# Projection: bias rows stored in sixteen pieces of 128 KB from SyncE, one behind the stores of each of sixteen units

### What does this kernel compute?

```python
h = rmsnorm(x, g_attn[l])
proj = h @ w_in                      # (2048 + 128 tokens) x 1024 x 2896
a_q, a_k, a_v, i_q, i_k, i_w, b_q, b_k, b_v, f_z = jnp.split(proj, offs, axis=-1)
...
bias = rel_bias[t5_bucket(sel_pos - qpos[..., None])]      # group A only
logits = einsum(q, k_sel) * HEAD_DIM ** -0.5 + bias
```

### Which lines change?

The store of `rel_t` from GpSimd, and GpSimd's wait for it, are gone. SyncE issues it instead in sixteen pieces of eight rows of `rel_t` (8 heads x 8 rows x 2 KB = 128 KB), one behind the stores of each unit from unit 0 of block 11 to unit 0 of block 14. At the end of the phase SyncE waits for all sixteen.

```diff
-        REL_AT = 10
+        REL_AT, SPREAD = 10, 8
...
+            def spread_rel(i):
+                rows = slice(i * SPREAD, (i + 1) * SPREAD)
+                sp.wait_ge(ev("rel_out"), 1)
+                sp.dma_start(d["rel_t"][rows, :].rearrange("p (h r) -> h p r", h=HA), rel.unsqueeze(1).to_broadcast([HA, SPREAD, RELW]))\
+                  .then_inc(ev("st_rel"), 16)
+
...
                 if step[0] == "unit":
                     store(step[1], step[2])
+                    after = unit_no[step[1], step[2]] - unit_no[REL_AT + 1, 0]
+                    if 0 <= after < P // SPREAD:
+                        spread_rel(after)
...
+            sp.wait_ge(ev("st_rel"), 16 * P // SPREAD)
...
-            pool.wait_ge(ev("rel_out"), 1)
-            pool.dma_start(d["rel_t"][:, :].rearrange("p (h r) -> h p r", h=HA), rel.unsqueeze(1).to_broadcast([HA, P, RELW])).then_inc(ev("sw_st_rel"), 16)
-            pool.wait_ge(ev("sw_st_rel"), 16)
```

### What did one profiled run look like?

One profiled execution on the slowest core, in us unless ns is written; L12 is line 12 of the kernel. 1 busy time (PEld: TensorE's weight loads), 2 busy tenths in 40 slices (PEclk: granted clock), 3 DMA queues, 4 the chain that ended last, 5 costly groups with the idle time before them and its releaser, 6 DMA issues. The chain is left out here.

```text
span 4919.4 us, 56872 instructions
## 1 busy us (share of the span) xinstructions
PE 4268.2 (87%) x20062; PEld 3271.9 (67%) x20062; DVE 2392.9 (49%) x4716; ACT 2009.3 (41%) x3516; POOL 188.4 (4%) x224
## 2 busy tenths in 40 slices
PE   7997979997577888898789967797999999999998
PEld 6897967776334444442244535687989898989887
DVE  5322247776587777851134522343434352525354
ACT  4111126665576777752222312223334242424243
POOL 0000000000110000000000000010000000000000
PEclk9998989998688889897689978898999999999999
DMA  4344353331411010001165447565444354444454
GB/s 135 100 135 122 118 151 78 78 78 34 109 49 44 24 39 20 20 7 28 29 205 190 141 109 147 165 204 175 154 137 168 127 169 135 146 155 151 148 163 146
DMA packets 478509, 557.84 MB, mean 113 GB/s; under 512 B 95433, under 2 KB 388177, under 8 KB 473981
## 3 DMA queue, kind: packets, MB, share of 16 engines
q1 hardware_dynamic: 461122, 497.73, 33.3%
q0 software_dynamic: 17120, 56.65, 4.0%
HBM read 444.45 MB, written 109.83 MB: 113 GB/s over the span
## 5 line engine op out<-in xcount | busy, mean ns | idle before, releaser
L2199 DVE TENSOR_TENSOR w_lo<-w_raw,w_hi 128x2048 fp32r<-128x2048 f32 x192 | 440.2, 2293 | 643.3 <-ACT w_hi L2164 629.2
L2164 ACT CAST w_hi<-w_raw 128x2048 fp32r<-128x2048 f32 x192 | 366.7, 1910 | 568.1 <-PE ps_y L2149 541.1
L2128 PE MATMUL ps_u<-h_hi,w_hi 128*128 128x384 f32 (+1 forms) x1536 | 505.9, 329 | 48.9 <-DMA h_lo<-h2lo 27.0
L2130 PE MATMUL ps_u<-h_hi,w_lo 128*128 128x384 f32 (+1 forms) x1536 | 503.4, 328 | 0.0
L2129 PE MATMUL ps_u<-h_lo,w_hi 128*128 128x384 f32 (+1 forms) x1536 | 503.3, 328 | 0.0
L2147 PE MATMUL ps_y<-w_hi,hid_hi 128*128 128x512 f32 x1088 | 423.5, 389 | 0.6 <-DVE w_lo L2199 0.4
L2149 PE MATMUL ps_y<-w_hi,hid_lo 128*128 128x512 f32 x1088 | 423.4, 389 | 0.0
L2148 PE MATMUL ps_y<-w_lo,hid_hi 128*128 128x512 f32 x1088 | 423.3, 389 | 0.0
L332 PE MATMUL ps_u<-hT_hi,wi_hi 128*128 128x436 f32 (+1 forms) x920 | 341.7, 371 | 46.7 <-DVE o_lo L494 29.9
L334 PE MATMUL ps_u<-hT_hi,wi_lo 128*128 128x436 f32 (+1 forms) x920 | 335.9, 365 | 0.0
L333 PE MATMUL ps_u<-hT_lo,wi_hi 128*128 128x436 f32 (+1 forms) x920 | 335.7, 365 | 0.0
(11 more groups left out here) (261 smaller groups left out, 8209.7 us busy)
## 6 DMA issues: line engine op xcount, KB each, us to landing
w_raw<-in_w_up SPq DMA_DIRECT2D x96, 1024.0 KB, 5.3
w_raw<-in_w_down SPq DMA_DIRECT2D x96, 1024.0 KB, 4.9
k_rows_b<-in_cache_b_k SPq DMA_DIRECT2D x32, 1024.0 KB, 11.9
v_rows_b<-in_cache_b_v SPq DMA_DIRECT2D x32, 1024.0 KB, 5.3
part_hi<-o_hi SPq DMA_DIRECT2D x68, 218.0 KB, 2.0
part_lo<-o_lo SPq DMA_DIRECT2D x68, 218.0 KB, 2.2
wi_raw<-in_w_in SPq DMA_DIRECT2D x18, 512.0 KB, 4.3
mx<-mixed SPq DMA_DIRECT2D x17, 512.0 KB, 6.5
```

Source lines behind the costliest of these rows:

```text
L2128: pe.matmul(out, w_hi[s][:, c], h_hi[:, k, 0:w], start=(k == 0), stop=False)
L2130: mm = pe.matmul(out, w_lo[s][:, c], h_hi[:, k, 0:w], start=False, stop=(k == KD - 1))
L2164: act.copy(w_hi[i % 2][:, :], raw[i % RAW][:, :]).then_inc(ev("w_hi"), 1)
L2199: nc.vector.tensor_tensor(w_lo[i % 2][:, :], raw[i % RAW][:, :], w_hi[i % 2][:, :].bitcast(FP32), ALU.subtract)\
```

### What were the times without the change?

| | before |
|---|---|
| median of three runs | 4916.42 us |
| the profiled execution's own time | 4921.45 us |
| its span in the profile | 4919.4 us |
| mean granted TensorE clock | 0.915 |
| TensorE matmul busy | 4268.2 us (87%) |
| VectorE busy | 2392.9 us (49%) |
| ScalarE busy | 2009.3 us (41%) |
| GpSimd busy | 188.4 us (4%) |

### What happened to the run time?

New time over old: 0.9928, so faster.

The changed kernel took 4882.08 us (median of five runs, 4877.27 to 4884.21) against 4916.42 us before: a ratio of 0.9928 with a 95% interval of 0.9914 to 0.9943, or 34 us less.

A forecast was written before the change was run, and what follows sets the result against it. The prediction took TensorE as the bound where the change acts, except in the hole made by the bias store. It summed 4916 - 35 + 2 = 4883 us, with a range from 4869 to 4903 us.

The forecast's parts named there:

- The bias store makes a hole of 29.9 us: Single 2 MB store, 50.5 us to land, delays part stores; ScalarE waits 44.2 us at L401, TensorE stands still 29.9 us.
- The hole with its aftermath costs 35 us: Blocks 11 and 12, at 56.86 and 27.92 us, exceed block 10's 24.90 us by 31.96 + 3.02 = 35 us.
- What is won here reaches the end: Phases run one after the other and TensorE ends this one, so the 35 us should come off the whole time.
- A piece of about 3.2 us fits into some 6 us of slack: On SyncE's queue, units of 5.0 us: part stores, needed two units later, can bear about 3 us of delay.
- 2 us are given back at the block ends: At block ends, weights and 1 MB of rows go over the same engines; 2 us allowed for it.
- The rival, in which a shared queue builds up a backlog: ScalarE waits about 2 us in sixteen units, 32 us back, about 4915 us; chance 0.20 for within 0.5%.

### Why was the prediction right?

The main cause: before the change one 2 MB store that reads only eight partitions took 50.5 us, and the projection's own output stores were held up behind it on the same DMA engines; TensorE ran out of PSUM buffers, stood still for 29.9 us and went on at a lowered clock (0.57 of full speed in the first 5 us). Spread one piece per unit, the same bytes fit between those stores. From the end of block 10 to block 14 the kernel takes 78.59 us in place of 113.16 us, 34.6 us less, and the medians fell by 34.3 us, from 4916.42 to 4882.08 us. That the spacing does it was shown: with the store in one piece from SyncE the kernel took 1.0002 of the time before, with sixteen pieces issued back to back 0.9997, with sixteen spaced pieces left on GpSimd 0.9940, with the spaced pieces on SyncE 0.9928.

That the forecast of 4883 us came within 1 us of the measured 4882.08 us is partly luck: the median of the unchanged kernel alone was 4911.0, 4916.42 and 4917.63 us on three occasions. What was right is the gain of some 33 us and where it came from.

Point by point, what the prediction said:

- *The bias store makes a hole of 29.9 us in a stage that TensorE otherwise bounds.* Right. With the store left out altogether the stage ran without a gap at full clock, and the kernel took 4877.92 us.
- *The hole with its aftermath costs 35 us, read as the excess of blocks 11 and 12 over block 10 (31.96 + 3.02 us).* Right: 31.56 + 3.01 us came back in those two blocks. Taking whole blocks mattered: the wait alone, 29.9 us, would have missed nearly 5 us, which fell where TensorE restarted with a granted clock of 0.57 to 0.62.
- *What is won here reaches the end, since the phases run in sequence.* Right for the medians, 34 us. Single executions scatter by several us in the later sparse phases, so one pair of profiles would have said 44 us.
- *A piece of about 3.2 us fits into some 6 us of slack behind each unit's stores.* Right that it fits. The piece was sized short: issued from GpSimd, twelve of the spaced pieces took 4.8 us (median) to land. The slack was under-sized too: with four pieces of 512 KB, about 10 us each at the 50 GB/s of the burst from SyncE, ScalarE waited up to 9.2 us at a time for stores, and still only 2.3 us in all reached TensorE. The prediction had counted the two output buffers and not the two PSUM buffers behind them.
- *2 us are given back at the block ends, where weights and rows share the engines.* This term missed: in the stage it measured nothing. The sixteen units took 77.41 us of TensorE with the pieces and 77.42 us without any bias store. SyncE issued a little more slowly at one block end (4.25 us for one transfer, 3.83 us without the store), but no wait followed from it. The error of 2 us is within the scatter of the runs.
- *The rival, in which a shared queue builds up a backlog and gives 32 us back*, didn't happen at one piece per unit: ScalarE waited for no store at all. A backlog came only without spacing, and then as one hole: sixteen pieces back to back took 36.60 us to issue, and TensorE waited 33.3 us.

What the prediction didn't ask is why 2 MB take 50.5 us. The source decides: a store of the same size and destination from GpSimd, in one burst, but read from 128 partitions, landed in 12.6 us and the kernel took 4877.17 us, as fast as with the change. While the eight-partition burst from SyncE ran alone, the DMA share was 0.47, or 7.5 of 16 engines, at 50 GB/s. The Trainium skill, on the page "DMA: Bandwidth & Descriptors", section "Rules for kernel authors", says that the slowest dimension of the access patterns larger than one sets how many engines a transfer gets, so that an outermost size under 16 keeps it on at most that many. The trace agrees on the number: the outermost dimension is the eight heads, and about eight engines were busy. But the number is not the main part of the slowness. By the shares of GpSimd's queue in the trace, 34.1% of 16 engines over 60 us before and 9.6% with 128 partitions, the 2 MB cost an estimated 327 us of engine time against 92 us: each engine itself needed 3.6 times as long for the same amount, out of a landing time that was 4.0 times as long. Whether the eight partitions slow it or the reading of each row 128 times, which also went away, was not told apart. The same section says that issuing from several engines doesn't help bandwidth, as all run on the same DMA engines. The trace agrees: while the burst was in GpSimd's queue, SyncE needed 19.55 us to issue a store that otherwise takes 0.32 us, and with the burst moved to SyncE the kernel took 1.0002 of the time before.

### What carries over to other kernels?

When a stage stops for a store that is itself small and quick, look in the DMA view for the transfer ahead of it whose time to landing is out of line with its bytes. Either widen its source or space it by the stage's own rhythm; another issuing engine, or cutting without spacing, gained nothing here. Widening was shown only with other bytes that already lay on 128 partitions; what it costs to spread the bias rows there first was not measured. Size such a gain as the excess of whole blocks over an undisturbed one, so that the clock's recovery is in it, and compare the piece's length with the slack of all buffers in the chain, here the output buffers and the PSUM buffers together.

### What did the runs show of the hardware that had not been expected?

- A long narrow transfer holds up not only the transfers behind it but their issue: behind the burst from SyncE the next two issues took 14.76 and 20.86 us in place of 0.38 and 0.32 us. With the burst in GpSimd's queue a store from SyncE took 19.55 us to issue, so another queue gave no shelter.
- The burst from SyncE ran steadily at 50 GB/s with the DMA share at 0.47; 2 MB from 128 partitions, sharing the engines with other traffic, took 12.6 us to land, a quarter of the 50.5 us from eight. Most of the difference is the pace of each engine: an estimated 327 us of engine time from eight partitions and 92 us from 128, by the queue's shares of 34.1% and 9.6% of 16 engines in 60 us.
- The lowered clock itself was foreseen, but not its course. While TensorE stood still before the change, the granted clock was 0.50, its level of 1.2 GHz, from 375 to 390 us. Work began again at 389.6 us; in the next three stretches of 5 us the clock was 0.57, 1.00 and, after TensorE had run short of work again, 0.62.
